# Layer 1 attention: ones between the heads of the value tiles, and a third token block kept in DRAM

### What does this kernel compute?

```python
DILATED_GROUPS = ((128, 1), (512, 4), (2048, 16))   # (window, dilation)

def dilated_mixture_attention(h, w_qkv, w_out):
    qkv = (h @ w_qkv).reshape(b, s, N_GROUPS_B, 3, H_B, HEAD_DIM)
    for gi, (win, dil) in enumerate(DILATED_GROUPS):
        q, k, v = ...                       # by residue class of the dilation
        o, lse = banded_attention(q, k, v, slopes, dil, win // (2 * dil), BLOCK_B)
        ...
    wts = jax.nn.softmax(jnp.stack(lses), axis=0)
    o = jnp.einsum('gbsh,gbshd->bshd', wts, jnp.stack(outs))
    return o.reshape(b, s, H_B * HEAD_DIM) @ w_out
```

### What was edited?

A value tile becomes 192 columns wide: 64 of head 0, 64 of ones, 64 of head 1. One matmul with columns 0 to 127 gives head 0's sums in partitions 0 to 63 of bank 4 and its denominator in 64 to 127; one with columns 64 to 191 gives head 1's denominator in partitions 0 to 63 of bank 5 and its sums above. The matmuls with the matrix of ones go. Logarithm and division are made in two halves of 64 partitions. The wider tiles need more space, so block 2 of xT is copied out and back too, and its output projection is made in one piece of eight terms after the attention.

```diff
@@ -437,7 +437,7 @@
 
     def spill(self, si, tb):
 
-        if tb < 2:
+        if tb < 3:
             yield ("spill", (si, tb))
 
     def downs(self, l, si, part, tb0, tb1):
@@ -469,7 +469,8 @@
         yield from self.release(9)
 
     def outproj(self, si, part, tb):
-        n = self.take(("ob", 4 * part), 0)
+
+        n = self.take(("ob", 0))
         for oc in range(8):
             yield ("o1", (si, part, tb, oc), self.bank(), n)
             yield None
@@ -484,7 +485,7 @@
             if slot == 0 and some == (0, 1):
 
                 yield from self.rest(filler)
-                filler, pieces, done, at = (self.projections(si, j + 1), 36, 0, 0) if j < 7 else (final, 27, 0, 0)
+                filler, pieces, done, at = (self.projections(si, j + 1), 36, 0, 0) if j < 7 else (final, 19, 0, 0)
             for k, gi in enumerate(some):
                 yield ("s1", (si, j, slot, gi), (scored + k) % 2)
             if before is not None:
@@ -492,6 +493,8 @@
                 if before[:3] == (6, 3, (4,)):
                     for tb in (0, 1):
                         yield ("reload", (si, tb))
+                if before[:3] == (7, 3, (0, 1)):
+                    yield ("reload", (si, 2))
             first = self.pt
             for k, gi in enumerate(some):
                 yield ("e1", (si, j, slot, gi), scored % 2, self.pt)
@@ -521,12 +524,14 @@
 
     def final1(self, si):
 
-        for tb in (3, 2, 0, 1):
+        for tb in (3, 0, 1):
             yield from self.outproj(si, 0, tb)
-        yield from self.release(4)
 
     def layer1(self, si):
         self.use_banks(range(8))
+        for g in range(3):
+            for odd in range(2):
+                yield ("ones1", (si, odd, g))
         for g in (2, 1, 0):
             yield from self.tables1(si, 0, g)
         yield from self.rest(self.around(self.projections(si, 0), self.norm(1, si, 3, "act", 3)))
@@ -535,8 +540,8 @@
         self.use_banks(range(8))
         yield from self.rest(self.outproj(si, 1, 0))
         for tb in range(1, 4):
-            yield from self.rest(self.around(self.outproj(si, 1, tb), self.norm(3, si, tb - 1, "act", 4)))
-        yield from self.release(4)
+            yield from self.rest(self.around(self.outproj(si, 2 if tb == 2 else 1, tb), self.norm(3, si, tb - 1, "act", 4)))
+        yield from self.release(8)
 
     def steps(self):
         for tb in range(2):
@@ -597,16 +602,19 @@
 
         self.Bh = SCR[:, 0:16384].rearrange("p (j r u) -> p j r u", j=8, r=16)
 
-        XV = self.xT[:, 0:2].rearrange("p b c t -> p (b c t)").bitcast(BF16)
-        odd = [SCR[:, 16384 + 2048 * i:18432 + 2048 * i] for i in range(9)]
-        even = [XV[:, 2048 * i:2048 * i + 2048] for i in range(8)] + [SCR[:, 34816:36864]]
-        self.Q1 = [[s[g].rearrange("p (r u) -> p r u", r=16) for g in range(3)] for s in (even, odd)]
-        self.K1 = [[s[3 + g] for g in range(3)] for s in (even, odd)]
-        self.V1 = [[s[6 + g].rearrange("p (n d) -> p n d", n=16) for g in range(3)] for s in (even, odd)]
+
+        XV = self.xT[:, 0:3].rearrange("p b c t -> p (b c t)").bitcast(BF16)
+        even = [XV[:, 7168 * g:7168 * g + 7168] for g in range(3)]
+        odd = [SCR[:, 16384 + 7168 * g:23552 + 7168 * g] for g in range(2)]
+        self.Q1 = [[s[:, 0:2048] for s in even], [s[:, 0:2048] for s in odd] + [SCR[:, 30720:32768]]]
+        self.Q1 = [[q.rearrange("p (r u) -> p r u", r=16) for q in s] for s in self.Q1]
+        self.K1 = [[s[:, 2048:4096] for s in even], [s[:, 2048:4096] for s in odd] + [SCR[:, 32768:34816]]]
+        self.V1 = [[s[:, 4096:7168] for s in even], [s[:, 4096:7168] for s in odd] + [XV[:, 21504:24576]]]
+        self.V1 = [[v.rearrange("p (n k d) -> p n k d", n=16, k=3) for v in s] for s in self.V1]
 
         self.TG = [self.TB[:, 0:1024], self.TB[:, 1024:2048], self.TB[:, 2048:2304]]
         self.DG = [self.D1[:, 0:512], self.D1[:, 512:1024], self.D1[:, 1024:1152]]
-        self.XS = nc.dram_tensor("xs", [2, 128, 8, 512], F32).ap()
+        self.XS = nc.dram_tensor("xs", [3, 128, 8, 512], F32).ap()
 
         self.pe = Queue(nc.tensor)
         self.act = Queue(nc.scalar)
@@ -740,7 +748,7 @@
             nc.sync.dma_start(out=self.XS[tb], in_=self.xT[:, tb]).then_inc(*self.s_spill[tb].up((si, tb), 16))
         elif kind == "reload":
             si, tb = step[1]
-            sp.wait_ge(self.s_pv, ("pv1", (si, 6, 3, 4)))
+            sp.wait_ge(self.s_pv, ("pv1", (si, 7, 3, 0) if tb == 2 else (si, 6, 3, 4)))
             sp.wait_ge(self.s_spill[tb], (si, tb))
             nc.sync.dma_start(out=self.xT[:, tb], in_=self.XS[tb]).then_inc(*self.s_x[tb].up(("reload", si, tb), 16))
         elif kind == "store":
@@ -769,6 +777,13 @@
             pool.wait_ge(self.s_tile, self.newest)
             nc.gpsimd.dma_start(out=self.WD[fi], in_=self.wts[self.wd_index[("d", l, f)]]).then_inc(
                 *self.s_wd[fi].up((l, si, f), 16))
+        elif kind == "ones1":
+
+            _, (si, odd, g) = step
+            pool.wait_ge(self.s_tile, self.newest)
+            for tb in ((0,), (0, 1), (1, 2))[g] if not odd else (2,) if g == 2 else ():
+                pool.wait_ge(self.s_spill[tb], (si, tb))
+            nc.gpsimd.memset(self.V1[odd][g][:, :, 1, :], 1.0).then_inc(*self.s_pool.up(("ones1", si, odd, g)))
         elif kind == "square" and step[-1] == "pool":
             _, event, tb, c, _ = step
             self.square_waits(pool, event)
@@ -957,28 +972,28 @@
                 self.open_bank(5)
             pe.wait_ge(self.s_mul, ("m1", event))
             pe.wait_ge(self.s_dve, ("v1", (si, j, g, 3)))
-
-            prob = [self.PT[:, pt % NPT, hd, :].rearrange("p (r u) -> p r u", r=8) for hd in range(2)]
-            sums, dens = (PS[bank].rearrange("p (r u) -> p r u", r=8) for bank in (4, 5))
-            for i, (tile, _, place, places, lo, hi) in enumerate(tiles):
-                for hd, rows in ((0, slice(0, 64)), (1, slice(64, 128))):
-                    nc.tensor.matmul(sums[rows, place:place + places, lo:hi], self.V1[j % 2][g][:, tile, 64 * hd:64 * hd + 64],
-                                     prob[hd][:, place:place + places, lo:hi], start=(gi == 0 and i == 0),
-                                     stop=(gi == 4 and i == len(tiles) - 1), skip_group_check=True)
-            for hd, rows in ((0, slice(0, 64)), (1, slice(64, 128))):
-                mm = nc.tensor.matmul(dens[rows, :, ulo:uhi], self.ONES[:, 0:64], prob[hd][:, :, ulo:uhi], start=(gi == 0),
-                                      stop=(gi == 4), skip_group_check=True)
+            pe.wait_ge(self.s_pool, ("ones1", si, j % 2, g))
+
+
+            for hd in range(2):
+                prob = self.PT[:, pt % NPT, hd, :].rearrange("p (r u) -> p r u", r=8)
+                sums = PS[4 + hd].rearrange("p (r u) -> p r u", r=8)
+                for i, (tile, _, place, places, lo, hi) in enumerate(tiles):
+                    mm = nc.tensor.matmul(sums[:, place:place + places, lo:hi], self.V1[j % 2][g][:, tile, hd:hd + 2, :].rearrange("p k d -> p (k d)"),
+                                          prob[:, place:place + places, lo:hi], start=(gi == 0 and i == 0),
+                                          stop=(gi == 4 and i == len(tiles) - 1), skip_group_check=True)
             mm.then_inc(*self.s_pv.up(("pv", pt)))
             self.s_pv.after["pv1", event] = self.s_pv.count
         elif kind == "o1":
             _, event, bank, n = step
             si, part, tb, oc = event
-            weights(*range(n, n + 4))
-            pe.wait_ge(self.s_dve, ("divide1", (si, 4 * part + 3, 3)))
+            kcs = (range(0, 4), range(4, 8), range(8))[part]
+            weights(*[n + kc for kc in kcs])
+            pe.wait_ge(self.s_dve, ("divide1", (si, kcs[-1], 3)))
             self.open_bank(bank)
-            for kc in range(4):
+            for kc in kcs:
                 mm = nc.tensor.matmul(PS[bank][:, :], RING[:, (n + kc) % NSLOT, 128 * oc:128 * oc + 128],
-                                      self.Bh[:, 4 * part + kc, :, 32 * tb:32 * tb + 32], start=(kc == 0), stop=(kc == 3))
+                                      self.Bh[:, kc, :, 32 * tb:32 * tb + 32], start=(kc == kcs[0]), stop=(kc == kcs[-1]))
             mm.then_inc(*self.s_tile.up(("o1", event)))
             self.newest = ("o1", event)
 
@@ -1063,7 +1078,8 @@
             _, event = step
             act.wait_ge(self.s_pv, ("pv1", event + (4,)))
             act.wait_ge(self.s_dve, self.newest_divide)
-            nc.scalar.activation(out=self.RD[:, :], in_=PS[5][:, :], func=AF.Ln).then_inc(*self.s_act.up("ln"))
+            nc.scalar.activation(out=self.RD[0:64, :], in_=PS[4][64:128, :], func=AF.Ln).then_inc(*self.s_act.up("ln"))
+            nc.scalar.activation(out=self.RD[64:128, :], in_=PS[5][0:64, :], func=AF.Ln).then_inc(*self.s_act.up("ln"))
             act.wait_ge(self.s_act, "ln")
             nc.scalar.activation(out=self.RD[:, :], in_=self.RD[:, :], func=AF.Exp, scale=-1.0).then_inc(
```

(25 more changed lines are left out.)

### What did one profiled run look like?

How to read it: one execution, slowest core, us unless ns; L and a number is a source line. 1 busy time by engine, 2 the same in 40 slices (tenths; PEclk the granted TensorE clock), 3 DMA queues, 4 the chain that set the end, 5 groups by cost and what they waited for, 6 DMA issues and landing times.

```text
span 3881.1 us, 70964 instructions; the slowest of 8 cores (3875.5 to 3881.1 us)
## 1 busy us (share of the span) xinstructions
PE 3769.8 (97%) x28480; PEld 1940.4 (50%) x28480; DVE 1509.6 (39%) x2478; ACT 1261.0 (32%) x1862; POOL 324.5 (8%) x546
## 2 busy tenths in 40 slices
PE   7999999999999989999999999999999999899998
PEld 3444444566666644444444444445666666344444
DVE  5672222433334364221467612124343434632214
ACT  5861011234333343101267510122333333421012
POOL 2111010000000000101021110100000000010000
PEclk9999999999999999999999999999999999999999
DMA  5214132121212223414322240421221221233212
GB/s 120 34 23 71 20 55 36 58 34 29 31 29 32 29 63 44 58 21 59 98 88 34 33 68 12 63 49 42 31 31 29 31 31 29 58 55 47 33 25 87
DMA packets 73037, 176.56 MB, mean 45 GB/s; under 512 B 8336, under 2 KB 8336, under 8 KB 70288
## 3 DMA queue, kind: packets, MB, share of 16 engines
q0 software_dynamic: 66816, 121.66, 21.2%
q1 hardware_dynamic: 5904, 50.36, 3.6%
HBM read 268.46 MB, written 25.17 MB: 76 GB/s over the span
## 4 chain that ended last, share of the span: by engine, by line
PE 86%; ACT 6%; DVE 4%; issue 3%; DMA 1%; ACTq 0%; DVEq 0%; SPq 0%
PE ps L903 31%; PE ps L834 18%; PE ps L914 16%; PE ps L930 7%; ACT PT L1059 2%; PE ps L945 2%; PE ps L980 2%; PE ps L965 2%; PE ps L891 2%; DVE A L1121 2%; PE ps L969 1%; PE ps L823 1%; PE ps L861 1%; PE ps L877 1%; PE ps L881 1%
## 5 line engine op out<-in xcount | busy, mean ns | idle before, releaser
L903 PE MATMUL ps<-A,RING 128*128 128x512 bf16 x5632 | 1227.7, 380 | 14.7 <-DVE xT L1169 8.7
L903 PEld LDWEIGHTS ps<-A,RING 128*128 128x128 bf16 x5632 | 552.0, 98 | 688.1 <-issue 31.7
L834 PE MATMUL ps<-A,RING 128*128 128x512 bf16 x3712 | 840.5, 381 | 14.8 <-ACT SCR L1047 3.3
L1086 ACT ACTIVATE PT<-ps 128x512 bf16<-128x512 f32 x352 | 210.0, 597 | 1267.0 <-PE ps L903 1266.9
L1178 DVE TENSOR_TENSOR SCR<-ps,PT 128x512 bf16<-128x512 f32 x352 | 243.1, 691 | 958.3 <-PE ps L903 929.7
L914 PE MATMUL ps<-SCR 128*128 128x512 bf16 x2816 | 611.2, 379 | 0.0
L834 PEld LDWEIGHTS ps<-A,RING 128*128 128x128 bf16 x3712 | 349.4, 98 | 456.6 <-issue 64.6
L1059 ACT ACTIVATE PT<-ps 128x1024 bf16<-128x1024 f32 (+2 forms) x320 | 296.2, 968 | 581.6 <-PE ps L945 581.6
L765 POOL DMA_DIRECT2D RING<-wts x376 | 200.1, 537 | 3149.7 <-PE ps L903 1284.4
L914 PEld LDWEIGHTS ps<-SCR 128*128 128x128 bf16 x2816 | 275.5, 98 | 332.3
L930 PE MATMUL ps<-RING,A 128*128 128x128 bf16 x6144 | 373.1, 222 | 6.3 <-DVE SCR L1199 2.1
(11 more groups left out here) (69 smaller groups left out, 2200.8 us busy)
## 6 DMA issues: line engine op xcount, KB each, us to landing
RING<-wts POOLq DMA_DIRECT2D x376, 256.0 KB, 4.5
SCR<-wts POOLq DMA_DIRECT2D x88, 256.0 KB, 7.6
xT<-xin SPq DMA_DIRECT2D x7, 2048.0 KB, 9.6
xs<-xT SPq DMA_DIRECT2D x4, 2048.0 KB, 6.7
xT<-xs SPq DMA_DIRECT2D x4, 2048.0 KB, 12.2
yout<-xT SPq DMA_DIRECT2D x4, 2048.0 KB, 6.9
yout<-xT SPq DMA_DIRECT2D x16, 512.0 KB, 3.1
xT<-xin SPq DMA_DIRECT2D x4, 512.0 KB, 8.5
```

The costliest lines, as they stand in the source:

```text
L834: mm = nc.tensor.matmul(PS[bank][:, :], unit(n, kc), A[:, kc, TS[tb]], start=(kc == 0), stop=(kc == 7))
L903: mm = nc.tensor.matmul(PS[bank][:, :], unit(u, kc), A[:, kc, TS[tb]], start=(kc == 0), stop=(kc == 7))
L1086: nc.scalar.activation(out=self.SG[:, sg % NPT, :], in_=PS[bg][:, :], func=AF.Silu).then_inc(*self.s_act.up(("silu", sg)))
```

### What were the times without the change?

| | |
|---|---|
| median, lowest of 3 runs | 3884.42 us, 3883.55 us |
| the profiled execution: time, span | 3882.15 us, 3881.1 us |
| TensorE, VectorE, ScalarE, GpSimd busy | 97%, 39%, 32%, 8% |
| chain of waits by engine | PE 86%, ACT 6%, DVE 4%, issue 3% |
| value projections, L930, 128 moving columns: 6144 matmuls | 373.1 us |
| filler (L834, L930) waiting for a copy by VectorE (L1199, L1206) | 42 times, 11.2 us |
| filler (L834) waiting for a copy by ScalarE (L1047) | 12 times, 6.6 us |
| output projection (L980) waiting for VectorE (L1169) | 13 times, 22.5 us |
| granted TensorE clock, all cores | 0.995 to 0.996 |

### Did it help?

The edit cost 2.0% of the run time.

The changed kernel takes 3965.17 us against 3884.6 us before, both medians of four executions: ratio 1.0203, 95% interval 1.0187 to 1.0219. It is slower; whether by more than 2% the interval leaves open. The profiled execution took 3958.23 us (before 3882.15 us), its span is 3957.2 us on the slowest core (before 3881.1 us), and the granted clock of the cores is 0.989 to 0.992 (before 0.995 to 0.996).

What follows compares the result with a forecast made beforehand. TensorE, busy 97% of the span, was taken to bound the kernel. Denominators -119.5, weight loads +20, waits +63 (VectorE's copies), +11 (ScalarE's) and +8 (last head pair) gave -17 us, so 3867 us, range 3830 to 3900.

Steps and rivals of the forecast that it cites:

- the saving that was to pay for them: On TensorE: 119.5 us for removed layer 1 denominator matmuls, less 20 us for wider weight loads, 99.5 us in all.
- 42 waits for VectorE's copies: Behind each slot's logarithm, exponential and division: 42 TensorE waits grow by 1.5 us each, 63 us.
- those for ScalarE's: Where ScalarE empties the banks, 12 to 14 places: chain 0.6 us longer, with TensorE's earlier arrival about 11 us.
- the last head pair: In the last head pair, with less projection work between the slots: 8 x 1 us of new waiting.
- Half the partitions take as long: Logarithms and divisions of 64 partitions: expected to be no shorter each, so the chain grows by 1.29 us.
- The denominator matmuls cost 119.5 us, their busy time: Layer 1 on TensorE: removing the denominator matmuls saves 75.0 + 23.4 + 21.1 = 119.5 us.
- Loading 128 columns of weights instead of 64: In the value matmuls on TensorE: costs some 35 us if the load sets the pace, otherwise none; 20 us taken.
- Nothing on the clock: The forecast sum has no term for the granted clock.
- The third block's copies and the moved output projection are hidden: The third block's copy out and back and the moved output projection should be hidden; moved matmuls cost the same.
- The prediction's case for a slower kernel: Whole kernel: weight load sets the pace, 35 us, and stopped following pieces double the 63 us: 3948 us; chance of slower 0.03.
- its 22 us for the other waits: Term in the 3948 us sum beside the doubled 63 us, for waits on ScalarE's copies and in the last head pair.
- The chance of 0.03 for slower: Whole kernel against the 2% bound: slower 0.03, within 2% 0.90, faster by over 2% 0.07.

### Why was the prediction wrong?

The prediction was 3867 us, no change; the kernel takes 3965 us against 3885 us before. **The main cause of the loss is the wait of TensorE behind two instructions added to a chain that had no slack.** At the end of each slot, a logarithm, an exponential and a division run one after another, and the next copy of a PSUM bank queues behind them, while TensorE has only two banks to work in. The change adds a second logarithm (0.59 us) and a second division (0.69 us). TensorE's idle time rose from 92 to 176 us. Doubling the chain alone, in the kernel before, cost 96 us; the changed kernel with the chain as short as before took 3857 us, 25 us less than the kernel before. These waits were forecast, nearly in their size. What the prediction had wrong is the saving that was to pay for them: 99.5 us were expected from TensorE's matmuls, and 20 us came.

Point by point:

- *42 waits for VectorE's copies would grow by 63 us, those for ScalarE's by 11 us, the last head pair by 8 us, 82 us in all.* Right in the mechanism and near in size: 71.7, 10.5 and 5.3 us, 87.5 us in all. It was read from 42 waits of 0.27 us each: so small, they say that the queue is just full, and not that it doesn't matter.
- *Half the partitions take as long.* Right: 0.59 us against 0.60 us, and 0.69 us both times. By the Trainium skill, "VectorE: DVE Perf Modes", section on the TRN2 errata, such an instruction's time is a fixed part plus the elements per partition; by its figure for PSUM sources an estimate is 0.66 us for the division, and the trace, with 0.69 us, agrees that only the 512 elements of a partition count.
- *The denominator matmuls cost 119.5 us, their busy time.* **This step failed.** Busy time over count was taken for the price of a matmul in the stream. It is not, where matmuls come in pairs or in short runs. In the kernel before, the matmuls of the two heads use 64 weight columns each, in different halves of the array, and run at the same time: two of 512 columns are over in 0.39 us, as long as one alone. Forced into one half, the pair took 0.60 us and values and denominators together 104 us more. The row's busy time also holds the latency of each short run, in which the next kind of matmul is already streaming. From start to start values and denominators took 161 us. The change gives up these halves: its full-width value matmuls take 141 us, where the half-width ones took 75.5 us. So it removed 85.5 us, added 66 us, and saved 20 us instead of 99.5 us (119.5 less 20). The rows of the kernel before could have told it: the 384 denominator matmuls of 512 moving columns have 75.0 us of busy time, 2.6 columns a nanosecond, where the 2816 of full width (L914) move 2.36. The Trainium skill, "TensorEngine Tiling (Array Packing)", Key Properties, says that different tiles of the array can load weights and multiply in parallel; the trace agrees, with starts 3 to 4 ns apart in a pair.
- *Loading 128 columns of weights instead of 64 gives back some 20 us.* Wrong too, in size and in reason: the value matmuls took 66 us more, and not for the load. Full-width value matmuls with 64 moving columns start every 29 ns (16 in 0.47 us), so the load sets no pace; what they lost is the other half beside them. The 34 ns that one of them seemed to take before was busy time again.
- *Nothing on the clock.* That left out some 13 us. Behind 12 of the 42 waits, which are now 1.9 to 2.2 us long, the granted clock fell for 3.4 us; before, it fell behind none of them. The value projections (L945), unchanged, take 381 us from start to start, before 368 us. The mean clock went from 0.995 to 0.990.
- *The third block's copies and the moved output projection are hidden.* Right, as far as a cost goes: with the short chain the kernel is 25 us faster than before, 5 us more than the matmuls account for.

By the terms: the matmuls gave 80 us less than forecast, idle time took 2 us more (84 us against 82 us), and the clock cost 13 us on the value projections: -17 + 80 + 2 + 13 = 78 us, against the 76 us between the profiled spans. The prediction's case for a slower kernel, 3948 us, had doubled waits and a slow weight load (its 22 us for the other waits are 19 us by its own terms, 11 and 8). Neither came true: the time was lost on the 119.5 us, for which no other value was considered. The chance of 0.03 for slower was too small for that reason.

### What carries over to other kernels?

Before a matmul is counted as saved, look at whether it runs alone: compare the end of a pair with the mean duration of one, divide its moving columns by its busy time and compare with matmuls of full width (here 2.6 against 2.36 a nanosecond), and take distances between starts, not busy time. Two outputs of 64 columns in different halves of the array already cost here what one does, and widening one of them to the full array to take the other along gives that back: here 161 us became 141 us, and not the 62 us that the forecast saving would have left. A serial chain between two engines that ended in a queue with many tiny waits (42 of 0.27 us) was full here; each instruction added to it was paid each time around, 0.85 us of waiting for a division of 0.69 us, and splitting an instruction by partitions makes two of the same length.

### What did the runs show of the hardware?

As the trace records it, the two halves of the array did not keep to the order of the program among each other. With all value matmuls of a group issued for head 0 and then for head 1, the starts in groups of four and four were still in pairs, 10 to 17 ns apart, and the kernel was no slower beyond the uncertainty (ratio 1.0012, interval 0.9973 to 1.0051).

Some waits near 2 us were followed by a stretch at half clock: of the 42 waits of the changed kernel for VectorE's copies, 1.90 to 2.25 us long, 12 were, each time for 3.41 us. Three stretches of the changed kernel around one wait of 1.96 us that ended at 959.79 us, all engines (columns: stretch, length, busy us and instructions of each engine, granted clock, DMA share, GB/s):

```profile
core 6: us, PE busy (x) PEld busy (x) DVE busy (x) ACT busy (x) POOL busy (x), PEclk, DMA share, GB/s
954.00:959.00 5.00, 3.83 (x24) 1.68 (x21) 2.84 (x7) 3.67 (x7) 0.53 (x1) 1.00 0.00 0
959.90:963.30 3.40, 3.40 (x37) 3.40 (x38) 0.47 (x2) 0.00 (x0) 0.00 (x0) 0.56 0.45 74
963.40:966.00 2.60, 2.60 (x51) 2.43 (x50) 0.98 (x2) 0.00 (x0) 0.00 (x0) 0.94 0.02 6
```

Right behind the wait the clock is at its lower level, 1.2 GHz, for nearly the whole 3.4 us (0.56 of full speed over the stretch). There the matmuls of 128 moving columns start every 107 ns (37 in the stretch, whose first 0.4 us were still at full clock); then the clock is back, and they start every 53 ns. Not every such wait did this: behind the one of 2.04 us that ended at 1091.36 us the clock stayed at 1.00.

Behind shorter waits at the same places no fall is on record: none of the 42 with one logarithm and two divisions (1.28 to 1.64 us), none of the 42 with the chain doubled in the kernel before (1.64 to 1.80 us). The latter's mean clock was 0.990 to 0.992 all the same; the falls that it has beyond those of the kernel before lie in the last head pair and just behind it, where waits are up to 4.6 us long. So the last 0.6 us of chain cost more than their length: of the 57 us between the profiled spans of the changed kernel and of that with one logarithm (3957.2 and 3900.3 us on the same core), 37.5 us are longer waits, and 14 us are the value projections, unchanged, which went from 367 to 381 us from start to start.
